# A transformer block with a mixture of experts: x alone in the first queues, another order of ScalarE, VectorE and TensorE work in the projections and the router

**Profile.** The page is one execution under the profiler, slowest core; times in us unless marked ns, Lnnn a source line. Parts: engine busy times, 40 slices in busy tenths (PEclk is TensorE's granted clock), DMA queues, the critical chain, the costliest instruction groups (busy, mean ns, idle before and its releaser), DMA issues.

```text
span 1241.7 us, 15691 instructions
## 1 busy us (share of the span) xinstructions
PE 1167.4 (94%) x5643; PEld 916.7 (74%) x5643; DVE 855.3 (69%) x976; ACT 760.0 (61%) x903; POOL 470.6 (38%) x307
## 2 busy tenths in 40 slices
PE   2978999999999999997499999999999999999997
PEld 1766768888888888887377777777777777777676
DVE  4487672233342523436899999999999999999784
ACT  4234474212332332225399999899998999998855
POOL 1002000000000401100368878877788788786100
PEclk8998999999999999999599999999999999999999
DMA  9100311333323224353589999999999999999531
GB/s 353 38 1 1 102 42 61 102 102 102 100 77 96 77 84 163 118 196 137 210 313 378 385 380 383 381 381 385 387 380 392 385 382 388 390 383 392 189 130 51
DMA packets 90168, 279.34 MB, mean 225 GB/s; under 512 B 17296, under 2 KB 51088, under 8 KB 64400
## 3 DMA queue, kind: packets, MB, share of 16 engines
q1 hardware_dynamic: 72480, 265.31, 56.1%
q0 software_dynamic: 10400, 8.42, 2.4%
q10 hardware_dynamic: 7248, 5.06, 1.3%
HBM read 283.19 MB, written 21.23 MB: 245 GB/s over the span
## 4 chain that ended last, share of the span: by engine, by line
PE 88%; DVE 6%; ACT 3%; issue 1%; ACTq 1%; DMA 1%; POOL 0%; POOLq 0%; SPq 0%; DVEq 0%
PE bank L1653 18%; PE bank L1655 18%; PE bank L1654 17%; PE bank L1978 10%; PE bank L1982 9%; PE bank L1969 5%; PE bank L1990 4%; PE bank L1747 1%; PE bank L1778 1%; PE bank L1871 1%; PE bank L1770 1%; ACTq L667 1%; PE bank L1647 0%; DVE piece_lo L1105 0%; PE bank L1749 0%
## 5 line engine op out<-in xcount | busy, mean ns | idle before, releaser
L1498 DVE TENSOR_TENSOR gu_lo<-gu,gu_hi 128x2048 fp32r<-128x2048 f32 x130 | 292.2, 2288 | 30.2 <-ACT gu_hi L927 30.1
L927 ACT ACTIVATE gu_hi<-gu 128x2048 fp32r<-128x2048 f32 x130 | 241.5, 1910 | 0.0
L1252 DVE TENSOR_TENSOR unit_lo<-unit_raw,unit_hi 128x2048 fp32r<-128x2048 f32 (+1 forms) x36 | 80.3, 2231 | 146.3 <-ACT unit_hi L817 146.3
L601 POOL DMA_INDIRECT xg<-m_rows,idx_x x65 | 132.8, 2043 | 67.0 <-PE bank L1969 63.6
L1504 DVE TENSOR_TENSOR dn_lo<-dn,dn_hi 128x2048 fp32r<-128x2048 f32 x65 | 148.2, 2281 | 1.1 <-ACT dn_hi L950 1.1
L817 ACT ACTIVATE unit_hi<-unit_raw 128x2048 fp32r<-128x2048 f32 (+1 forms) x36 | 65.5, 1820 | 127.7 <-PE bank L1655 127.7
L1978 PE MATMUL bank<-gu_hi,xs 128*128 128x512 f32 x520 | 137.5, 407 | 2.6 <-DVE xs L1511 2.6
L1982 PE MATMUL bank<-gu_lo,xs 128*128 128x512 f32 x520 | 129.1, 391 | 0.0
L609 POOL COPY idx_y<-tabs 64x1 int32 (+1 forms) x65 | 124.3, 1912 | 0.0
L950 ACT ACTIVATE dn_hi<-dn 128x2048 fp32r<-128x2048 f32 x65 | 124.2, 1910 | 0.0
L1982 PEld LDWEIGHTS bank<-gu_lo,xs 128*128 128x128 f32 x520 | 98.3, 189 | 20.6
(11 more groups left out here) (335 smaller groups left out, 2308.7 us busy)
## 6 DMA issues: line engine op xcount, KB each, us to landing
gu<-in_w_e_gate_dram SPq DMA_DIRECT2D x65, 1024.0 KB, 8.9
gu<-in_w_e_up_dram SPq DMA_DIRECT2D x65, 1024.0 KB, 14.1
dn<-in_w_e_down_dram SPq DMA_DIRECT2D x65, 1024.0 KB, 10.0
unit_raw<-in_w_in_dram SPq DMA_DIRECT2D x20, 1024.0 KB, 5.1
unit_raw<-in_w_gproj_dram SPq DMA_DIRECT2D x8, 768.0 KB, 4.3
unit_raw<-in_w_mla_o_dram SPq DMA_DIRECT2D x4, 1024.0 KB, 4.7
unit_raw<-in_w_out_dram SPq DMA_DIRECT2D x4, 1024.0 KB, 4.9
wpg<-in_w_ple_gate_dram SPq DMA_DIRECT2D x4, 1024.0 KB, 14.2
```

The lines of the kernel that those rows point to most:

```text
L601: pool.indirect_dma_start(out=xg[b][0:CAP, :], out_offset=None, in_=m_dram[:, :], in_offset=bass.IndirectOffsetOnAxis(ap=idx_x[b][:], axis=0),
L927: act.activation(gu_hi[b][:, :, c].rearrange("p r k n -> p r (k n)"), gu[u][:, :, c].rearrange("p r k n -> p r (k n)"), ACT.Copy).then_inc ...
L1498: dve.tensor_tensor(*(m[:, :, c].rearrange("p r k n -> p r (k n)") for m in (gu_lo[u], gu[u])), gu_hi[u % 2][:, :, c].rearrange("p r k n - ...
```

**Starting point.**

| what | value |
|---|---|
| median of three runs | 1243.83 us |
| profiled execution | 1243.48 us |
| its span | 1241.7 us |
| mean granted TensorE clock | 0.976 |
| TensorE busy | 1167.4 us (94%) |
| VectorE busy | 855.3 us (69%) |
| ScalarE busy | 760.0 us (61%) |
| GpSimd busy | 470.6 us (38%) |
| loads of x, four of 512 KB, issue to landing | 7.9 us (median) |
| table loads of ScalarE in the chain, at 11.78 and 14.24 us | 1.28 us each |

**Computes.**

```python
a = rmsnorm(x, g_mix)
z_u, z_v, c_q, c_kv, k_rope, gate_a, gate_b = split(a @ w_in)      # 1536, 1536, 384, 256, 64, 1024, 1024
y_a = (gelu(z_u) * (mask(w_spatial) @ layernorm(gelu(z_v)) + b_spatial)) @ w_gproj   # in blocks of 128 tokens
q = rmsnorm(c_q, g_cq) @ w_uq          # 8 heads, 128 plain + 64 rotary columns
k, v = split(rmsnorm(c_kv, g_ckv) @ w_ukv)                          # 8 heads, 128 + 128 columns
y_b = softmax(mask(scale * [q, rope(q_pe)] @ [k, rope(k_rope)].T)) @ v @ w_mla_o
h = x + (sigmoid(gate_a) * y_a + sigmoid(gate_b) * y_b) @ w_out
m = rmsnorm(h, g_moe)
group = top1(softmax(m @ w_router_g) + b)                           # 1 of 8 groups
e1, e2 = top2(softmax((m @ w_router_e)[group]) + b)                 # 2 of 8 experts in it
h = h + sum of weight_e * ((silu(m @ w_gate[e]) * (m @ w_up[e])) @ w_down[e]) for e in e1, e2
h = h + sigmoid(rmsnorm(h, g_ple) @ w_ple_gate) * (p @ w_ple_proj)
return rmsnorm(h, g_final)
```

**Patch.** In the first stages ScalarE issues no transfer before x has been normalised: gains, rotary tables and biases are issued between later steps. One Sqrt is done ahead of the wait for x. The splits of the rotary weights, of the second half of the query weights and of the key-value weights move forward, to new places in memory where needed. The spatial weights are turned between the first query products, through one bank. All keys come before the first head's scores, all values behind them, and VectorE takes the value evacuations and some rotary work after the first maxima. In the router, token tiles 0 and 1 are turned ahead of the last token tile's columns of the output product, the roots and copies are in another order, and VectorE writes its constants earlier. The first four gathers read their indices from the table itself, without a copy, and the tables for extra blocks are made ahead of the first split of an expert's weights.

```diff
@@ memory and banks
-        wpe_hi = [at(f"wpe_hi{i}", (148, 144)[i], [P, 3, 4, ROPE], F32R) for i in range(2)]
+        wpe_hi = [at(f"wpe_hi{i}", (148, 92)[i], [P, 3, 4, ROPE], F32R) for i in range(2)]
-        uq_hi = [at(f"uq_hi{i}", (138, 132)[i], [P, 3, 4, NOPE], F32R) for i in range(2)]
+        uq_hi = [at(f"uq_hi{i}", (138, 124)[i], [P, 3, 4, NOPE], F32R) for i in range(2)]
-        Q_BANKS = [5, 6, 7, 0, 5, 6, 7, 0, 5, 6, 7, 5]
+        Q_BANKS = [0, 5, 6, 7, 5, 3, 4, 5, 3, 4, 5, 3]
@@ gpsimd: gather
-                pool.tensor_copy(idx_x[b][:], toks[:, bass.ds(e, 1)]).then_inc(ix_ok, 1)
-                pool.wait_ge(ix_ok, e + 1)
+                if isinstance(e, int) and e < NBUF:
+                    rows = toks[:, e:e + 1]
+                else:
+                    rows = idx_x[b][:]
+                    pool.tensor_copy(rows, toks[:, bass.ds(e, 1)]).then_inc(ix_ok, 1)
+                    pool.wait_ge(ix_ok, e - (NBUF - 1))
@@ scalar: start
-            (the eight act.dma_start of gains, tables and biases)
+            def gains_in(): ...       # the same three
+            def rope_tables_in(): ... # the same two
+            def biases_in(): ...      # the same three
             act.wait_ge(ident_ok, 1)
+            act.activation(rstd[:, 2 * NT:2 * NT + 1], eps[:], ACT.Sqrt)
@@ scalar: projections
-            for c in range(4):
-                c_square(c)
+            def ukv_top(k): ...
+            def spatial_out(b): ...
+            gains_in()
+            c_square(0)
+            wpe_top(0)
+            uq_top(1)
+            c_square(1)
+            wpe_top(1)
+            rope_tables_in()
+            c_square(2)
+            biases_in()
+            c_square(3)
             c_root(0)
+            ukv_top(0)
             c_square(4)
             for c in range(3):
                 c_top(c)
+            ukv_top(1)
             c_root(1)
-            for b in range(3):
-                act.wait_ge(ws_mm, b + 1)
-                act.activation(wsT[:, 4 * b:4 * b + 4].rearrange("p g t -> p (g t)"), bank[1 + b][:], ACT.Copy)\
-                    .then_inc(ws_sb, 1)
-            for c in range(3, 5):
-                c_top(c)
-            wpe_top(0)
-            rope_top(0)
             for a in range(16):
...
-                if a == 1:
-                    uq_top(1)
+                if a < 3:
+                    spatial_out(a)
                 if a == 2:
-                    wpe_top(1)
-                if a in (5, 6, 9, 10):
-                    rope_top((5, 6, 9, 10).index(a) + 1)
-                if a in (5, 6):
-                    arrived(act, PC_UKV)
-                    act.activation(ukv_hi[:, a - 5], piece(PC_UKV)[:, a - 5], ACT.Copy).then_inc(w_top, 1)
+                    for c in range(3, 5):
+                        c_top(c)
+                if a in (5, 8, 11, 13):
+                    rope_top((5, 8, 11, 13).index(a))
...
             softmax_exp(0)
+            rope_top(4)
@@ scalar: router
             second_root(0)
             second_root(1)
-            m_top(0)
-            m_top(1)
             second_root(2)
+            for t in range(NT):
+                m_top(t)
+            second_root(3)
             rows_scaled(0)
             rows_scaled(1)
-            m_top(2)
-            m_top(3)
-            second_root(3)
@@ vector: projections
-            for c in range(4):
-                c_out(c)
+            c_out(0)
+            wpe_rest(0)
+            c_out(1)
+            uq_rest(1)
+            c_out(2)
+            wpe_rest(1)
+            c_out(3)
...
+            dve.wait_ge(rope_in, 32)
+            dve.wait_ge(kr_mm, 1)
+            rope_parts(0, 7).then_inc(kr_mul, 1)
+            for k in range(2):
+                ukv_rest(k)
+            pe_parts(0)
+            rope_rest(0)
+            pe_parts(1)
+            rope_rest(1)
+            pe_parts(2)
+            rope_rest(2)
+            pe_parts(3)
...
             maxima(0)
+            value_out(0)
+            value_out(1)
+            rope_rest(3)
+            value_out(2)
+            value_out(3)
+            rope_rest(4)
             for n in range(4, 8):
                 value_out(n)
@@ vector: router
             second_gain(2)
+            (iota8, iota8up)
+            second_gain(3)
+            link(dve.tensor_scalar(sel[:, NT], ones[:, 0:NE], 0.0, None, ALU.mult))
             m_rest(0)
             m_rest(1)
+            m_rest(2)
             second_inverse(2)
-            second_gain(3)
-            m_rest(2)
             m_rest(3)
             second_inverse(3)
-            (iota8, iota8up, the wait for masks_ok, sel[:, NT])
...
+            extra_blocks()
             gate_up_rest(0, 0, 0)
-            extra_blocks()
@@ tensor
+            (the spatial weights turned after query products 0, 1 and 2, into bank 0, four groups each time)
-            for j in range(4):
-                keys(j)
-                values(j)
-            for j in range(4, 8):
+            for j in range(8):
                 keys(j)
             pe.wait_ge(qkA_sb, 14)
-            pe.wait_ge(qkD_sb, 8)
-            pe.wait_ge(rope_lo, 5)
+            pe.wait_ge(qkD_sb, 1)
             head_scores(0)
-            for j in range(4, 8):
+            for j in range(8):
                 values(j)
...
             last_columns(0, 2)
             last_columns(1, 2)
+            turn_second(0)
+            turn_second(1)
             last_columns(0, 3)
             last_columns(1, 3)
-            turn_second(0)
-            turn_second(1)
             turn_second(2)
```

More of the change, by code:

```diff
@@ L264, in build @@
         w_top, w_rest = sem("w_top"), sem("w_rest")
-        W_KR, W_UQ, W_UKV = 6, 7, 11
+        W_KR, W_UQ, W_PE, W_UKV = 6, (7, 9), (8, 10), 11
         A_SPLIT = 2 * NT
@@ L601, in gather @@
                 pool.indirect_dma_start(out=xg[b][0:CAP, :], out_offset=None, in_=m_dram[:, :],
-                                        in_offset=bass.IndirectOffsetOnAxis(ap=idx_x[b][:], axis=0),
+                                        in_offset=bass.IndirectOffsetOnAxis(ap=rows, axis=0),
                                         bounds_check=last_row, oob_is_err=False).then_inc(xg_in[b], 16)
@@ L642, in _ @@
                     pool.tensor_copy(idx_y[0][:], tabs[:, bass.ds(n, 1)]).then_inc(iy_ok, 1)
-                    pool.wait_ge(ix_ok, n + 1)
+                    pool.wait_ge(ix_ok, n - (NBUF - 1))
                     pool.wait_ge(iy_ok, n + 1)
@@ L662, in _, with gains_in, rope_tables_in, biases_in @@
         def _(act):
[L663 to L671, removed]
+            def gains_in():
+                with nc.allow_non_contiguous_dma(reason="gains, one per partition"):
+                    act.dma_start(gcq[:], g_cq[0].rearrange("(k p) -> p k", p=P)).then_inc(consts_in, 16)
+                    act.dma_start(gckv[:], g_ckv[0].rearrange("(k p) -> p k", p=P)).then_inc(consts_in, 16)
+                    act.dma_start(gvg[:], g_gv[0].rearrange("(k p) -> p k", p=P)).then_inc(consts_in, 16)
+            def rope_tables_in():
+                act.dma_start(cosT[:], cos_t).then_inc(rope_in, 16)
+                act.dma_start(sinT[:], sin_t).then_inc(rope_in, 16)
+            def biases_in():
+                act.dma_start(bsp[:], b_spatial[0:1].to_broadcast([P, NG, P])).then_inc(bias_in, 16)
+                act.dma_start(bias[:, 0], b_router_g[0:1, :].to_broadcast([P, NGRP])).then_inc(bias_in, 16)
+                act.dma_start(bias[:, 1:NGRP + 1], b_router_e[0:1].to_broadcast([P, NGRP, EPG])).then_inc(bias_in, 16)
             act.wait_ge(ident_ok, 1)
+            act.activation(rstd[:, 2 * NT:2 * NT + 1], eps[:], ACT.Sqrt)
             def row_root(src, trash, n, t, root):
@@ L715, in uq_top @@
                 arrived(act, PC_UQ + half)
[L716 to L720, removed]
+                act.wait_ge(x_mm, 2 * NT)
                 act.activation(uq_hi[half][:], nope(piece(PC_UQ + half)), ACT.Copy).then_inc(w_top, 1)
@@ L724, in wpe_top @@
                 act.wait_ge(wpe_ok, half + 1)
-                if half:
-                    act.wait_ge(kr_mm, 1)
                 act.activation(wpe_hi[half][:], wpe[half][:], ACT.Copy).then_inc(w_top, 1)
@@ L751, in c_top, with ukv_top, spatial_out @@
                 act.activation(c_hi[:, c], cT[:, c], ACT.Copy).then_inc(op_top, 1)
-            for c in range(4):
-                c_square(c)
+            def ukv_top(k):
+                arrived(act, PC_UKV)
+                act.wait_ge(c_mm, 4)
+                act.activation(ukv_hi[:, k], piece(PC_UKV)[:, k], ACT.Copy).then_inc(w_top, 1)
+            def spatial_out(b):
+                act.wait_ge(ws_mm, b + 1)
+                act.activation(wsT[:, 4 * b:4 * b + 4].rearrange("p g t -> p (g t)"), bank[0][:], ACT.Copy)\
+                    .then_inc(ws_sb, 1)
+            gains_in()
[8 more added lines that the diff above has]
+            c_square(3)
             c_root(0)
+            ukv_top(0)
             c_square(4)
```

(63 more changed lines are left out.)

**Predicted.** TensorE was taken to bound most of the kernel, so gains come only where it idles or runs at a low clock. Terms 8 + 13 + 5 + 1 = 27 us took 1243.8 to 1217 us, range 1208 to 1228 us.

**After the run.** The kernel now needs 1.6% less time.

The changed kernel took 1223.87 us (median of four runs, 1223.48 to 1224.56) against 1244.03 us before (four runs, 1242.47 to 1245.26): a ratio of 0.9839, with a 95% interval of 0.9822 to 0.9856, or 20.2 us less. The profiled execution took 1223.48 us, its span 1221.7 us, with a mean granted clock of 0.98. The forecast was 27 us less.

A forecast was written before the change was run, and what follows sets the result against it.

The forecast's parts named there:

- the two large terms: First stages: an earlier start on x, 8 us less, and query and key projections without waits and low clock, 13 us less.
- the term of the router: Router: last tile turned about 4 us earlier with two tiles turned inside the last product, constants off the chain 1 us; 5 us.
- The start: Kernel start: x alone in the queues arrives at about 6 us, root's table loaded during that wait; 5.5 + 2.5 = 8 us less.
- The projections: Query and key projections: most of 15.4 us of waits and low clock back, less some 2 us of VectorE work; 13 us.
- The first gather: Ahead of the first gather: the 2.13 us index copy goes, but VectorE has nearly as much work there; 1 us counted.
- The other side, 1248 us: Softmax stage: work behind first scores holds VectorE up, TensorE starves, its clock falls, gains are eaten; 1248 us, slower 0.02.

**Why the forecast of 27 us less came out as 20 us less.**

The direction was right, and so was the mechanism of the two large terms, though both were taken too small; the term of the router had the wrong sign. The main cause of the 20.2 us is that TensorE got rid of idle time, and of the low clock behind it, ahead of the first head's turn (the first transposes of softmax results): 27.8 us had been gained when the first head was turned (142.72 us before, 114.93 us after). The router gave 7.4 us of it back: with its order alone put back as it was, the kernel took 1216.46 us in place of 1223.87 us. That the sum came within 7 us is in part luck: start and projections gave 6.8 us more than forecast, and the router, which should have given 5 us, took about 7.7 us (2.0 us ahead of its first turn and 5.7 us behind it).

**The start, forecast 8 us, measured 10.4 us.** The mechanism was as forecast: ScalarE could look at x only when its last issue was through at 11.8 us. With the eight issues put back in front, and nothing else, the kernel took 1232.91 us, 9.0 us more, while x landed 1.1 us later at most. What was off is the size. The term was 5.5 us for x at about 6 us in place of 11.8 us (the difference is 5.8 us) and 2.5 us for two table loads of 1.28 us. The loads left the path, as counted, but ScalarE took up the first tile of x at 4.1 us, and the path now begins with the landing of the second tile at 7.9 us, which the forecast didn't consider. With the eight issues put back in front and one load behind them, the first product came 8.35 us later; of the other 2.0 us, 1.28 us are the second load, and the rest stays open. The Trainium skill, "ScalarE: Activation LUTs", section "What ACT_TABLE_LOAD costs", gives about 1283 ns for a load, which this trace shows, and a drain of about 1380 ns beside it, which it doesn't: the next activation began at 13.07 us, right behind the load of 11.78 us, and the measured 1.28 us are what counts here.

**The projections, forecast 13 us, measured 17.4 us.** The forecast had 15.4 us to win: two waits of TensorE of 5.0 and 5.2 us for weights that ScalarE and VectorE split late, and a stretch of low clock behind each. With the splits of the weights moved and all else as before, both waits and both low stretches were gone, the kernel took 1232.06 us in place of 1243.84 us, and TensorE needed 13.3 us less from the first projection product to the first head's turn, with 1.0 us of small waits in the same place. Two sizes were wrong. I took off 2 us for work pushed onto VectorE behind the first scores; TensorE was busy for 10.00 us of the stretch from 100 to 110 us and 9.92 us of the next, so that cost nothing that can be seen. And I left out the 1.8 us that TensorE had waited ahead of the first query product, behind the turned spatial weights. Of the 4.1 us that the moved splits alone don't give, 1.8 us are this wait and 1.0 us the small waits; the rest was not taken apart.

**The router, forecast 5 us less, measured 5.7 us more from the end of the output product to the scaled logits, with 1.8 us of turns already moved ahead of it.** This is the step that failed. I took it that with two tiles turned inside the last product the last tile would be turned about 4 us earlier. It was turned 3.1 us later, 10.0 us behind the end of the product in place of 6.9 us. The order of VectorE didn't fit: it had the residual sum and the gain of the last tile, which need the end of the product, ahead of the rests of tiles 0 and 1. Before, the three turns behind the product (about 2.8 us) covered the wait for the first rest. With two of them moved ahead, TensorE stood idle for 2.8 us, its granted clock fell from 2.4 to 1.2 GHz less than a microsecond after it had started again, and nearly all 32 pairs of router products took 0.43 us each in place of 0.22 us. With the two rests put ahead of that sum, the kernel took 1217.87 us, 6.0 us less, and the clock stayed at full through the same products and turns; the last tile was then turned 4.4 us behind the product. With the turns put back behind the product, and VectorE's order left alone, it took 1220.76 us. So with the rests late the early turns cost 3.1 us, and even with the rests early as well (1217.87 us) they bring nothing over the whole old order of the router, 1216.46 us. One part of this term came true: the constants, 1.4 us of the chain before, are gone from it.

**The first gather, forecast 1 us, measured nothing.** The index copy of 2.13 us is gone, but the transfer of the gathered rows took 5.39 us in place of 2.91 us. Before, the weight loads had ended when it ran (DMA share 0.05 over its stretch); now they were still on, since the first normalised rows, behind which they are issued, are scaled only after the slow last tile was turned: the first of them was issued 20.4 us ahead of the gather (561.5 us), against 26.9 us before (577.4 us). From 581.9 to 587.4 us the DMA share was 0.81. In the kernel with the rests early it was 0.90, and the gather took 6.55 us. With the router's old order, and the index copy gone all the same, the share was 0.16 and the gather took 2.9 us; so the missing copy isn't the cause. The Trainium skill, "DMA: Bandwidth & Descriptors", section "Queues, rings and completion order", says that each DMA engine takes turns between the queues that have work for it, a packet at a time; a gather that slows beside loads of another queue agrees with that. Even with the gather sooner, VectorE's own work bounds this place: with the router's old order the gathered rows were there at 578.1 us, but its tables and splits filled the time until 581.87 us, when the rows' rest could start. That part of the reasoning held.

**The other side, 1248 us, did not come.** It had the clock falling in the softmax stage, and its figure had no sum behind it. The clock fell in the router instead, which the forecast didn't consider.

**Where the early turns' gain went.** With the rests early the logits were scaled at 555.70 us, 3.0 us ahead of the old router order (558.74 us), so the new order of turns, rests and constants together did bring the router forward. The gain was lost behind it: VectorE then waited 2.24 us for the exponential, which ScalarE had behind four row scalings (4.25 us) and a table load, and the gather ran beside the loads. The first expert product came at 583.00 us, against 582.52 us with the old order. The difference of 1.4 us between the two medians is not to be read as a result: the intervals overlap (ratios to before of 0.9776 to 0.9808 and 0.9763 to 0.9796), and the profiled executions took 1216.32 and 1216.60 us. No run has the early turns and rests together with the old order of ScalarE, so what they could bring stays open.

**How far the clock is explained.** Half of the router's products stand ahead of the turn of the last tile, half behind it. In the three profiles in which TensorE waited ahead of the first router product (2.82 us twice, 1.01 us once), the clock fell during the first half; in the four without such a wait, three of them with the router as before, the first half ran at the full clock. The second half is less simple. Behind a wait of 0.50 us it ran at the full clock in the kernel before; behind one of 0.52 us, in the kernel with nothing but the splits of the weights moved, it ran at the low clock, and of the 13.1 us that this kernel had gained at the first head's turn 2.6 us were gone when its logits were scaled. What decides it stays open.

**What to carry to other kernels.**

Work of the bottleneck engine that is moved out of a stretch may have been covering a wait there; before it is moved, look up what the next instruction waits for and put that producer's work earlier in the same edit. A short gap of TensorE can cost more than its own length: look at the granted clock of the products behind it. And where engines run fixed lists, splits of weights that arrived long ago belong into idle time of the splitting engines, ahead of anything that waits for TensorE, and transfers that nobody needs soon belong behind the first work on the input.

**What the runs showed of the hardware.**

- Gaps of 2.82 and 1.01 us were followed by the low clock in the router, and in different ways: after 2.82 us it fell within the first microsecond of the products, after 1.01 us only 3 us into them, while TensorE was busy throughout.
- The length of the gap alone doesn't decide it. In the kernel before, a gap of 0.50 us between the router products and the last turn left the clock at full, and so did one of 1.80 us ahead of the first query product; with the splits of the weights moved and the router as before, a gap of 0.52 us in the first of these places was followed by the low clock at once.
- The issue of one transfer of 256 KB held ScalarE's queue for 6.71 us (6.87 us in the run with the issues in front), behind three transfers of gains, of 1 to 6 KB each; the next issues took 0.6 us each. When the same gains were issued at 20.8 us, beside weight loads, the first of them took 5.05 us, but it held no activation of x up any more.
- A gather of 64 rows took 2.91 us from issue to landing at a DMA share of 0.05 and 2.9 us at 0.16, and 5.39 and 6.55 us beside weight loads (0.81 and 0.90).
